# Statistics of FFN2 after the output projection, p projected first, convolution taps over a whole tile and partly on TensorE, half-size weight slots

**Profiler page.** One profiled execution on the slowest core, in us unless ns is written; L12 is line 12 of the kernel. 1 busy time (PEld: TensorE's weight loads), 2 busy tenths in 40 slices (PEclk: granted clock), 3 DMA queues, 4 the chain that ended last, 5 costly groups with the idle time before them and its releaser, 6 DMA issues.

```text
span 2576.1 us, 34803 instructions; the slowest of 8 cores (2562.8 to 2576.1 us)
## 1 busy us (share of the span) xinstructions
PE 2265.7 (88%) x11344; PEld 1115.2 (43%) x11344; DVE 1483.9 (58%) x2471; ACT 600.7 (23%) x1029; POOL 138.2 (5%) x227
## 2 busy tenths in 40 slices
PE   4899978999347999999998899999998899639997
PEld 2566543444124566544443344344443344313443
DVE  2222357778855268678644788774244788962223
ACT  2201232132113202330323203312113103222012
POOL 0011000100000020210010000110000000100001
PEclk8899999999669999999998999999999999869999
DMA  8679642423124498542271122442121122310222
GB/s 166 116 160 210 112 121 56 112 89 121 50 49 107 62 183 202 138 136 78 73 229 45 52 84 74 127 139 77 59 98 45 52 84 74 123 37 29 85 74 72
DMA packets 124188, 257.55 MB, mean 100 GB/s; under 512 B 11120, under 2 KB 93424, under 8 KB 109424
## 3 DMA queue, kind: packets, MB, share of 16 engines
q1 hardware_dynamic: 62208, 163.76, 18.8%
q0 software_dynamic: 61808, 91.57, 18.4%
HBM read 231.38 MB, written 67.18 MB: 116 GB/s over the span
## 4 chain that ended last, share of the span: by engine, by line
PE 83%; DVE 6%; issue 5%; DMA 4%; ACT 3%; POOL 0%; ACTq 0%; DVEq 0%; POOLq 0%
PE bank L653 80%; DVE hT L852 3%; DMA wr<-ffn_w_up 2%; PE bank L700 2%; DVE cacc L949 1%; DMA wr<-w_in 1%; DVE psc L921 1%; ACT sq L737 1%; PE bank L709 1%; ACT L749 0%; DMA wfold<-stage 0%; ACT rst L749 0%; DVE lnT L973 0%; ACT rst L752 0%; ACT ub L795 0%
## 5 line engine op out<-in xcount | busy, mean ns | idle before, releaser
L653 PE MATMUL bank<-hT,wr 128*128 128x512 bf16 (+1 forms) x7200 | 1440.6, 363 | 121.3 <-DVE hT L852 97.1
L653 PEld LDWEIGHTS bank<-hT,wr 128*128 128x128 bf16 x7200 | 710.0, 99 | 846.9 <-issue 155.2
L949 DVE SCALAR_TENSOR_TENSOR cacc<-ub,wh,cacc 128x512 f32<-128x512 bf16 (+1 forms) x1080 | 680.9, 687 | 0.0
L653 PE MATMUL bank<-actT,wr 128*128 128x512 bf16 (+1 forms) x3168 | 619.1, 357 | 2.8 <-ACT stage L803 2.8
L872 DVE TENSOR_TENSOR actT<-bank,tmpf 128x512 bf16<-128x512 f32 (+1 forms) x396 | 251.4, 635 | 607.4 <-PE bank L653 530.4
L764 ACT ACTIVATE tmpf<-bank 128x512 f32<-128x512 f32 (+1 forms) x396 | 217.6, 551 | 1118.8 <-PE bank L653 1117.4
L653 PEld LDWEIGHTS bank<-actT,wr 128*128 128x128 bf16 x3168 | 308.3, 97 | 309.4 <-issue 5.3
L892 DVE SCALAR_TENSOR_TENSOR x<-bank,x 128x512 f32<-128x512 f32 (+1 forms) x288 | 182.1, 633 | 210.7 <-PE bank L653 210.1
L737 ACT ACTIVATE sq<-x 128x512 bf16<-128x512 f32 (+1 forms) x288 | 150.9, 579 | 132.9 <-DVE x L892 132.9
L852 DVE SCALAR_TENSOR_TENSOR hT<-x,vecs_sb,rst 128x512 bf16<-128x512 f32 (+1 forms) x216 | 136.7, 689 | 62.8 <-ACT rst L752 61.7
L700 PE MATMUL bank<-sq,ones 128*128 128x512 bf16 (+1 forms) x288 | 75.6, 375 | 38.0 <-ACT sq L737 33.9
(11 more groups left out here) (55 smaller groups left out, 522.1 us busy)
## 6 DMA issues: line engine op xcount, KB each, us to landing
wr<-wc_ffn_d SPq DMA_DIRECT2D x24, 1024.0 KB, 6.2
wr<-wc_ffn_g SPq DMA_DIRECT2D x23, 1024.0 KB, 6.1
wr<-wc_ffn_u SPq DMA_DIRECT2D x23, 1024.0 KB, 5.2
x<-xT POOLq DMA_DIRECT2D x48, 256.0 KB, 22.5
outT<-x POOLq DMA_DIRECT2D x48, 256.0 KB, 4.2
wr<-wc_ffn_g SPq DMA_DIRECT2D x12, 768.0 KB, 7.0
wr<-wc_ffn_u SPq DMA_DIRECT2D x12, 768.0 KB, 4.9
wr<-wc_ffn_d SPq DMA_DIRECT2D x24, 384.0 KB, 3.2
```

The lines of the kernel that those rows point to most:

```text
L653: ins = pe.matmul(bank(u)[:, 0:n], lhsT=l, rhs=r, start=(i == 0), stop=(i == len(pairs) - 1))
L949: dve.scalar_tensor_tensor(out=y, in0=uin, scalar=w, in1=y, op0=ALU.mult, op1=ALU.add).then_inc(s_cv, mark("cv", (j, s, c, t)))
```

**Starting point.**

| what | before |
|---|---|
| median of 3 runs | 2577.63 us (2577.59 to 2577.64) |
| the profiled execution: time, span of its slowest core | 2577.77 us, 2576.1 us |
| spans of the 8 cores | 2562.8 to 2576.1 us |
| TensorE matmul busy | 2265.7 us (88%), 11344 matmuls |
| VectorE busy | 1483.9 us (58%) |
| ScalarE busy | 600.7 us (23%) |
| share of DMA engines' span, the two main queues | 18.8% and 18.4% |
| granted TensorE clock, mean of the slowest core | 0.938 |
| 1775 to 1850 us, inside an FFN stage | 75.00 us TensorE busy, 348 matmuls, clock 1.00 |
| 300 to 425 us, around proj(0) | 98.45 us TensorE busy in 125, clock 0.92 |

**Computes.**

```python
D_MODEL, BATCH, SEQ, D_FF, D_CONV, CONV_WIDTH = 1024, 4, 8192, 2816, 512, 31
POOL_WINDOWS = (2, 4, 8, 16)

x = x + 0.5 * _swiglu(_rmsnorm(x, ffn1_norm), ffn1_w_gate, ffn1_w_up, ffn1_w_down)
h = _rmsnorm(x, mix_norm)
proj = h @ w_in
a = proj[..., :D_CONV]
g = proj[..., D_CONV:2 * D_CONV]
p = proj[..., 2 * D_CONV:]
u = a * jax.nn.sigmoid(g)
u = _causal_depthwise_conv(u, conv_dw, conv_dw_b)       # 31 taps, each channel by itself
u = jax.nn.silu(_layernorm(u, conv_ln_g, conv_ln_b))
conv_out = u @ conv_pw
pool_out = _multiscale_pool(p, pool_w, pool_scale)      # trailing means over 2/4/8/16, minus the token
x = x + jnp.concatenate([conv_out, pool_out], axis=-1) @ w_out
x = x + 0.5 * _swiglu(_rmsnorm(x, ffn2_norm), ffn2_w_gate, ffn2_w_up, ffn2_w_down)
return _rmsnorm(x, final_norm)

def _swiglu(h, w_gate, w_up, w_down):
    return (jax.nn.silu(h @ w_gate) * (h @ w_up)) @ w_down
```

**Modification.**

- The squares and statistics of FFN2's norm are laid right behind each output projection, and only the product into `hT` is left for the time after proj(j+1); for the FFN1 of tile 1 the same ahead of proj(0).
- In proj, the first piece of columns takes p before a and g.
- A convolution tap runs over the whole tile (1041 or 1024 columns), and the LayerNorm of a tile starts when its last tap is done; `cacc` has a whole tile for each of four channel groups.
- In tiles 0 and 3, the first 8 of 31 taps are matmuls on TensorE with diagonal matrices, which ScalarE writes from an identity.
- Weight slots: 8 of 0.5 MB instead of 5 of 1 MB; FFN weights come two chunks of 128 at a time. The first eight gate and up chunks of FFN1 are read as f32 in tile 0 without a copy, and again as f32 with a copy in tile 1. Two of the first loads wait for x.
- LayerNorm's bf16 copy goes into `ub` and its squares into `lnT`, no longer through the ring of squares.

```diff
-NSLOT = 5
+X_FIRST = {4: 0, 6: 1}
+
+NSLOT = 8
+SLOT = 2048
 NRING = 6
 NSQ = 8
 NTMP = 3
-NR = 2
-NACC = 6
+NR = 3
 NLT = 2
+NTAP = 8
+PE_TAPS = (NTAP, 0, 0, NTAP)
...
+    def let_in(self, st):
+
+        if st.kind == "endconv":
+            for s in subs(st.j):
+                self.start_ln(st.j, s)
+            return
+        if st.kind == "pconv":
+            st.a["u"] = self.use()
+            self.credit -= dve_us(cols(st.j, st.s)[1])
+        elif st.kind == "conv":
+            self.credit -= dve_us(TILE_W[st.j])
+        elif st.kind == "diag":
+            st.a["d"] = self.ndiag
+            self.ndiag += 1
+        self.steps.append(st)
+
     def run_fill(self):
         while self.fill:
-            st, need = self.fill[0]
-            if need is not None and need not in self.passed:
+            st = self.fill[0]
+            if st.kind == "conv" and self.credit < dve_us(TILE_W[st.j]):
                 return
-            if st.kind != "conv":
-                self.fill.pop(0)
-                self.start_ln(st.j, st.s)
-                continue
-            cost = dve_us(cols(st.j, st.s)[1])
-            if self.credit < cost:
-                return
-            self.fill.pop(0)
-            self.credit -= cost
-            self.steps.append(st)
+            self.let_in(self.fill.pop(0))
 
     def drain_fill(self, j, s):
 
-        want = ("y", j, s, None, CC - 1)
-        while want not in self.passed:
-            while self.fill and (self.fill[0][1] is None or self.fill[0][1] in self.passed) and self.fill[0][0].s <= s \
-                    and self.fill[0][0].j <= j:
-                st, _ = self.fill.pop(0)
-                if st.kind == "conv":
-                    self.credit -= dve_us(cols(st.j, st.s)[1])
-                    self.steps.append(st)
-                else:
-                    self.start_ln(st.j, st.s)
-            self.force_one(self.lns)
+        while self.fill and self.fill[0].j == j:
+            self.let_in(self.fill.pop(0))
+        self.force(self.lns, ("y", j, s, None, CC - 1))
...
     def start_conv(self, j):
-        for s in subs(j):
-            for pair in ((0, 1), (2, 3)):
-                need = None
-                if s > 0 and pair[0] == 2:
-                    need = ("lnap", j, s - 1, None, CC - 1)
-                if s == 0 and j > 0 and pair[0] == 2:
-                    need = ("lnap", j - 1, len(WIDTHS[j - 1]) - 1, None, CC - 1)
-                for t in range(CONV_W):
-                    for c in pair:
-                        self.fill.append((Step("conv", j, s, {"c": c, "t": t}), need))
-            self.fill.append((Step("endconv", j, s, {}), None))
+        t0 = PE_TAPS[j]
+        for pair in ((0, 1), (2, 3)):
+            if t0:
+                for c in pair:
+                    self.fill.append(Step("diag", j, 0, {"c": c}))
+                    for s in subs(j):
+                        self.fill.append(Step("pconv", j, s, {"c": c}))
+            for t in range(t0, CONV_W):
+                for c in pair:
+                    self.fill.append(Step("conv", j, 0, {"c": c, "t": t}))
+        self.fill.append(Step("endconv", j, 0, {}))
...
-    def norm(self, f, j, s, c=None, need=None):
+    def squares(self, f, j, s, c):
 
         q = self.norms
-        if c is not None:
-            q.push(Step("sq", j, s, {"f": f, "c": c}))
-            if c < KC - 1:
-                return
-        q.push(Step("nst", j, s, {"f": f}), 2)
-        q.push(Step("rstd", j, s, {"f": f}))
+        q.push(Step("sq", j, s, {"f": f, "c": c}))
+        if c == KC - 1:
+            q.push(Step("nst", j, s, {"f": f}), 1)
+            q.push(Step("rstd", j, s, {"f": f}))
+
+    def apply(self, f, j, s, need=None):
...
-            self.ups(f, j, 0, self.gu(f, 0, 0, 4, ((0, 1), (1, 3))))
-            self.ups(f, j, 0, self.gu(f, 0, 4, 4))
+            a = [self.gu(f, 0, g, 1, False) for g in (0, 1)]
+            b = [self.gu(f, 0, 2, 2, False)]
+            self.ups(f, j, 0, a, (0, 1))
+            self.ups(f, j, 0, b, (0, 1))
+            self.ups(f, j, 0, a + b, (2,))
+            self.ups(f, j, 0, [self.gu(f, 0, g, 2, False) for g in (4, 6)])
         else:
-            self.ups(f, j, 0, self.gu(f, 0, 0, 4) + self.gu(f, 0, 4, 4))
-        self.ups(f, j, 0, self.gu(f, 0, 8, 3))
+            self.ups(f, j, 0, [self.gu(f, 0, g, 2) for g in (0, 2)])
+            self.ups(f, j, 0, [self.gu(f, 0, g, 2) for g in (4, 6)])
+        self.ups(f, j, 0, [self.gu(f, 0, 8, 2)])
+        self.ups(f, j, 0, [self.gu(f, 0, 10, 1)])
...
-    def proj(self, j, before_last=None):
-        wa = self.weight("w_in", 0, 8, 0, 512, ("w_in", 0))
-        wg = self.weight("w_in", 0, 8, 512, 512, ("w_in", 1))
-        wp = self.weight("w_in", 0, 8, 1024, 512, ("w_in", 2))
+    def proj(self, j):
+        wp = [self.weight("w_in", 0, 8, 1024 + 256 * z, 256, ("w_in", 4 + z)) for z in range(2)]
+        wa, wg = [], []
+        for z in range(2):
+            wa.append(self.weight("w_in", 0, 8, 256 * z, 256, ("w_in", z)))
+            wg.append(self.weight("w_in", 0, 8, 512 + 256 * z, 256, ("w_in", 2 + z)))
         if j > 0:
             self.add("uhist", j)
         for s in subs(j):
-            n = cols(j, s)[1]
             self.force(self.norms, ("h", j, s, "mix", KC - 1))
-            for c in range(CC):
-                self.add("glu", j, s, c=c, wa=wa, wg=wg, u1=self.use(), u2=self.use(), t=self.ntmp)
-                self.ntmp += 1
-                self.wuse[wa] = self.wuse[wg] = len(self.steps) - 1
-                self.pe(16, n, dve_us(n))
-            for c in range(CC):
-                if self.pools.items:
-                    self.force(self.pools, ("phist", j if s else j - 1, s - 1 if s else len(WIDTHS[j - 1]) - 1, None, None))
-                self.add("pin", j, s, c=c, wp=wp, u=self.use())
-                self.wuse[wp] = len(self.steps) - 1
-                self.pe(8, n, 0.0)
-            for c in range(CC):
-                self.pools.push(Step("pool", j, s, {"c": c}), 1)
-            self.pools.push(Step("phist", j, s, {}))
+            parts = (self.pins, self.glus) if s == 0 else (self.glus, self.pins)
+            parts[0](j, s, wa, wg, wp)
+            parts[1](j, s, wa, wg, wp)
             self.passed.add(("proj", j, s))
-        self.start_conv(j)
+
+    def glus(self, j, s, wa, wg, wp):
+        n = cols(j, s)[1]
+        for c in range(CC):
+            self.add("glu", j, s, c=c, wa=wa[c // 2], wg=wg[c // 2], cl=c % 2, u1=self.use(), u2=self.use(), t=self.ntmp)
+            self.ntmp += 1
+            self.wuse[wa[c // 2]] = self.wuse[wg[c // 2]] = len(self.steps) - 1
+            self.pe(16, n, dve_us(n))
+        if s == len(WIDTHS[j]) - 1:
+            self.start_conv(j)
+
+    def pins(self, j, s, wa, wg, wp):
+        n = cols(j, s)[1]
+        if self.pools.items:
+            self.force(self.pools, ("phist", j if s else j - 1, s - 1 if s else len(WIDTHS[j - 1]) - 1, None, None))
+        for c in range(CC):
+            self.add("pin", j, s, c=c, wp=wp[c // 2], cl=c % 2, u=self.use())
+            self.wuse[wp[c // 2]] = len(self.steps) - 1
+            self.pools.push(Step("pool", j, s, {"c": c}))
+            if c == CC - 1:
+                self.pools.push(Step("phist", j, s, {}))
+            self.pe(8, n, 0.0)
 
     def outp(self, j):
-        w = [self.weight("wfold", 0, 8, 0, 512), self.weight("wfold", 0, 8, 512, 512)]
+        w = [self.weight("wfold", 0, 8, 256 * z, 256) for z in range(4)]
         if self.pools.items:
             self.force(self.pools, ("phist", j, len(WIDTHS[j]) - 1, None, None))
         for s in subs(j):
             n = cols(j, s)[1]
             self.drain_fill(j, s)
             for dc in range(KC):
-                self.add("out", j, s, c=dc, w=w[dc // 4], dl=dc % 4, u=self.use())
-                self.wuse[w[dc // 4]] = len(self.steps) - 1
+                self.add("out", j, s, c=dc, w=w[dc // 2], dl=dc % 2, u=self.use())
+                self.wuse[w[dc // 2]] = len(self.steps) - 1
+                self.squares("ffn2", j, s, dc)
+                if j == NTILE - 1 and dc == KC - 1:
+                    self.apply("ffn2", j, s)
                 self.pe(8, n, dve_us(n))
+        if j < NTILE - 1:
+            for s in subs(j):
+                self.apply("ffn2", j, s, ("proj", j + 1, sub_at(j + 1, sum(cols(j, s)) - 1)))
...
         self.ffn("ffn1", 0, middle=lambda: [add("xload", 1, s) for s in subs(1)])
+        for s in subs(1):
+            for c in range(KC):
+                self.squares("ffn1", 1, s, c)
+        for s in subs(1):
+            self.apply("ffn1", 1, s, ("proj", 0, sub_at(0, sum(cols(1, s)) - 1)))
         self.proj(0)
-        self.force(self.norms, ("h", 0, 2, "mix", KC - 1))
-        for s in subs(1):
-            self.whole_norm("ffn1", 1, s, ("proj", 0, sub_at(0, sum(cols(1, s)) - 1)))
         self.ffn("ffn1", 1)
...
     def ffn2(self, j):
-        for s in subs(j):
-            need = None
```

(135 more changed lines are left out.)

88 lines of the change are left out of this document (41 added, 47 removed).

**After the run.** Run time went down by 6.9%.

The changed kernel takes 2400.1 us (median of 4 runs, 2395.3 to 2400.6) against 2577.6 us (4 runs, 2575.3 to 2577.6): ratio 0.9309, 95% interval 0.9293 to 0.9325, 177.5 us less.

What follows compares the result with a forecast made beforehand. TensorE was taken to bound the kernel, losing its time between stages. The terms summed as 2577.6 - 110 + 28 - 65 - 27 - 25 = 2379 us; predicted 2380 us, range 2330 to 2440 us.

Steps and rivals of the forecast that it cites:

- The waits in front of out(0) and out(3) shrink: Ends of tile 0's and tile 3's convolutions: TensorE idles 71 and 69 us; 110 us comes off.
- the clock's 27: Matmuls that no longer run at 0.56 to 0.89 of the clock give some 27 us.
- 60 and 9: End of tile 3's convolution: of 69 us idle, about 60 are the convolution's and 9 a norm's.
- as much as the two waits: Tiles 0 and 3: VectorE is rid of some 89 and 61 us, equal to TensorE's idle 71 and 69 us.
- LayerNorm behind the last tap leaves 20 us of waits: Convolution ends: LayerNorm now starts behind the whole tile's last tap, so 20 us of waits stay.
- Taps on TensorE cost 28 us: Tiles 0 and 3: 96 matmuls of 347 columns and 64 of 512 add about 28 us.
- Early statistics: -65 us: Between proj and FFN, three idles of 17 to 18 us: 50 us off; 15 more around proj(0) and FFN2(3).
- the way I named for a slower end: FFN stages: smaller ring starves TensorE, 48 load groups each 5 us late, 240 us, about 2620 us; slower has chance 0.02.
- The start gives 25 us: Kernel start: 48 us idle, waiting for weights behind x and later loads; smaller first loads take off 25.

**Why the prediction came out right, and where its reasons did not.**

The time was forecast at 2380 us and measured at 2400.1, inside the range of 2330 to 2440. That the sum came so near is in part luck, as terms that were too high and too low cancelled.

The main cause of the 177.5 us is two things that were each tested. First, no tap is left behind the FFN stage that runs beside the convolution. The kernel before had a third of tile 0's tap instructions (124 of 372) and over a quarter of tile 3's (71 of 248) there, and out(0) and out(3) took 118.8 and 89.6 us; they now take 46.6 and 31.1 us, 130.7 us less. With all taps on VectorE and cut into pieces again the kernel took 2580.9 us, the time of before. Second, FFN2's statistics (and those of tile 1's FFN1) are done ahead of proj: put back alone they cost 74 us (2474.1 us), and brought alone into the kernel before they save 81 us (2497.0 us).

Step by step:

- *The waits in front of out(0) and out(3) shrink: -110 us of idle time, and part of the clock's 27.* Right in size: the two stages gave 130.7 us with the clock in it. Of tile 3's 69 us of idle time in the kernel before, the trace puts 55.4 us down to the LayerNorm and 13.9 us to `hT`, where the forecast had 60 and 9. The reason failed. I said that VectorE is rid of 89 and 61 us, "as much as the two waits", as if its busy time ended the stage. With each tap cut into pieces again, at the unchanged places in the program, the kernel took 2401.5 us (one execution, but no stage changed by more than 2.8 us), and the last taps ended 44 and 49 us ahead of their FFN stages, where they end 45 and 49 us ahead in the changed kernel: fewer and longer instructions alone bring nothing that can be seen in the time. Whole-tile taps at sparser places took 2508 to 2512 us, some 94 us more than the changed kernel by the stages of the median core. What sets the end of the convolution is how many taps the placing rule gets in among TensorE's steps; it lets a tap in when a credit, cut off at 3.0 us, covers what the tap is charged. More get in because a whole tap is charged less (1.22 us against 1.38) and packs better under that limit, and because 32 taps in each of the two tiles went to TensorE (undone alone: 2450.5 us). VectorE busy for 70 us of 90 in the wait was true, and led astray: it showed who was late there, not why. In the FFN stages ahead, FFN1(1) and FFN2(2) of the kernel before, VectorE had had room:

```profile
412.00:645.00 233.00, 223.82 (x1025) 100.56 (x1026) 177.25 (x342) 51.79 (x87) 14.05 (x22) 0.97 0.38 106
2012.00:2223.00 211.00, 210.72 (x967) 94.16 (x968) 174.91 (x266) 44.72 (x71) 4.33 (x8) 0.99 0.26 82
```

  It was busy for 177 us of 233 and 175 of 211. By an estimate from the lengths of a tap, the ones left behind took 124 x 0.572 = 71 us and 71 x 0.744 = 53 us, so the 56 and 36 us of room would have held most of them, not all. A better placing rule alone in the kernel before was not run.
- *LayerNorm behind the last tap leaves 20 us of waits.* Too high for this kernel and too low in general. The last tap ends 45 us ahead of FFN1(1)'s end and 49 ahead of FFN2(2)'s, so LayerNorm is hidden. When taps end late it is dearer: the three LayerNorms of tile 0 follow each other, and with all taps on VectorE, 11 of them left behind, out(0) was 40.9 us longer. Even where the last tap ended only 0.7 us behind its FFN stage (tile 1, all taps in pieces on VectorE), the out stage was 36 us longer.
- *Taps on TensorE cost 28 us.* Mis-sized: without them proj(0)+FFN1(1) was 12.9 us shorter and proj(3)+FFN2(2) 24.0 us, 37 us. The trace shows 6.8 us of waits for the diagonal matrices (64 of them, 390 ns each on ScalarE, built right in front of the matmuls that need them):

```profile
PE bank L678 <- ACT diag L826: 6.8, 2, 3.5
```

- *Early statistics: -65 us, and part of the clock.* Right in mechanism, measured at 74 to 81 us with the clock. It was not had in full. At proj(1) 14.0 us of idle time stay, and the chain that ended last shows why:

```profile
721.14 16.43 DMA wr<-ffn_w_up
737.57 0.24 issue
737.82 4.20 PE bank L678 x24
```

  FFN2's first weights come as f32 into slots that come free late. With early statistics alone and the old slots, proj(1)+FFN2(0) took 284.8 us; in the changed kernel it takes 297.8. So the way I named for a slower end, a smaller ring that starves TensorE in 48 groups of loads, shows at one place: some 13 us. The chain puts most of them down to this wait, but slots and order of proj were not run apart, so that is not shown. Where the weights come from the bf16 copy, proj(2)+FFN2(1) differs by 1.6 us.
- *The clock gives 27 us.* In the traces of these two kernels the granted clock is at one of two levels, full or half. By that, a mean of 0.938 over 2576.1 us is an estimated 319 us at half speed, and a mean of 0.978 over 2399.1 us is 106 us. It fell with the idle stretches: 0.56 in the long one of before, 1.00 inside the FFN stages. The Trainium skill says the same in "TensorE: Matmul & The Clock Gate" (Part 1, The HAM clock gate): idle, the array is gated from 2.4 to 1.2 GHz. The trace agrees. What the clock gave shows in the busy time of TensorE's matmuls. It was 2265.7 us before, and is 2262.5 to 2269.0 us on the six cores of the changed kernel whose matmul records are complete, although 160 matmuls of an estimated 28 us came in. So the other matmuls took about 28 us less, as forecast. No run changed the clock alone; in the stages' times it cannot be told from the waits.
- *The start gives 25 us.* It gave 10.5. The waits from 0 to 100 us, in the changed kernel:

```profile
PE bank L726 <- ACT sq L771: 19.5, 1, 19.5
PE bank L678 <- DVE hT L895: 19.1, 3, 6.8
```

  And in the kernel before:

```profile
PE bank L653 <- DVE hT L852: 19.4, 3, 6.9
PE bank L700 <- ACT sq L737: 18.8, 1, 18.8
PE bank L653 <- DMA wr<-ffn_w_up: 10.2, 2, 7.0
```

  Only the wait for weights went; those for x and its norm don't depend on slots. I had taken the whole idle time as one for weights.

Taken together, the forecast had 110 + 65 + 25 = 200 us of idle time going and the busy time staying as it was (+28 - 27). The busy time stayed (on the six cores above, within 4 us), and the span of the slowest core fell by 177 us, so the idle time was forecast some 23 us too high. By the windows, the idle time at the ends of the two convolutions fell by 119 us instead of 110, that of the three stretches between proj and FFN by 30 instead of 50, and that of the start by 9.5 instead of 25.

What remained of the change beside the three parts (one LayerNorm start per tile, p first, slots) was 88 us slower than the kernel before with late taps and late statistics. In the changed kernel out(0), out(1) and out(3) take 46.6, 31.1 and 31.1 us, so nearly all of this is hidden, because the taps end early: the parts don't add up freely, they need one another. How much of those 88 us p first and the slots have was not run apart; out(0), out(1) and out(3) together are 95 us longer in it (155.8, 65.7 and 110.8 us against 118.8, 29.4 and 89.6), the other stages together a little shorter.

**What to carry to other kernels.**

An engine that is busy during a wait need not be short of time: look whether it had room in the stage ahead, and count which of its instructions stand behind the other engine's last step in program order. In a kernel whose order comes from a rule with a cost model, a change of an instruction's size can act first through that rule, so run the new instruction at the old places, and the old one at the new, before its duration is given the credit. Work that needs only a result which is already there (here sums of squares) goes ahead of the next stage that doesn't need it, and only the part that needs the freed buffer stays behind.

**What the runs showed of the hardware.**

A tap of 1024 columns took 1277 ns on VectorE and two of 512 took 2 x 744 = 1488, so some 211 ns an instruction are fixed. The Trainium skill states it in "VectorE: DVE Perf Modes", The TRN2 errata: "a single large tile pays it once; many small tiles pay it per-tile." The trace agrees. Yet with every tap cut into pieces at unchanged places in the program, the kernel took 2401.5 us against 2400.1: there the fixed part was worth nothing in time. From 400 to 425 us of that run VectorE was busy for 25.00 of 25 us, and TensorE for 25.00 too, at a clock of 1.00:

```profile
400.00:425.00 25.00, 25.00 (x117) 11.21 (x116) 25.00 (x50) 4.37 (x8) 2.77 (x4) 1.00 0.46 68
```

So in this stretch a VectorE that was busy all the time, and also emptied TensorE's banks, did not make TensorE wait.
